# Attention fold factor made on TensorE, LayerNorm weights moved, ScalarE's order changed, in a decoder layer on eight cores

**Trace summary.** The page is one execution under the profiler, slowest core; times in us unless marked ns, Lnnn a source line. Parts: engine busy times, 40 slices in busy tenths (PEclk is TensorE's granted clock), DMA queues, the critical chain, the costliest instruction groups (busy, mean ns, idle before and its releaser), DMA issues.

```text
span 2044.2 us, 35005 instructions; the slowest of 8 cores (2020.4 to 2044.2 us)
## 1 busy us (share of the span) xinstructions
PE 1543.9 (76%) x9320; PEld 724.8 (35%) x9320; DVE 1304.7 (64%) x2612; ACT 1083.7 (53%) x1557; POOL 648.5 (32%) x488
## 2 busy tenths in 40 slices
PE   0797789877986897764667777879977689867887
PEld 0333343443443443442233332333333233323333
DVE  3353566567767664655577775678855688654872
ACT  0043335754484567655346755569865678850340
POOL 1253555245433210532243221332212312123433
PEclk9776768768989898766878888889988799978898
DMA  9865546344544441233356655423453233534631
GB/s 259 236 171 123 151 134 173 114 148 120 148 142 118 111 129 44 60 96 105 121 106 141 134 129 168 134 65 105 134 155 111 78 94 106 156 102 138 209 121 42
DMA packets 152562, 262.21 MB, mean 128 GB/s; under 512 B 27875, under 2 KB 58900, under 8 KB 149046
## 3 DMA queue, kind: packets, MB, share of 16 engines
q1 hardware_dynamic: 142118, 237.67, 38.2%
q0 software_dynamic: 9680, 18.12, 6.1%
q10 hardware_dynamic: 576, 4.19, 0.7%
HBM read 230.14 MB, written 47.91 MB: 136 GB/s over the span
## 4 chain that ended last, share of the span: by engine, by line
PE 40%; DVE 29%; issue 15%; DMA 6%; ACT 6%; DVEq 1%; POOL 1%; SPq 1%; ACTq 0%; POOLq 0%
PE PP L888 35%; DVE OACC L1528 6%; DVE ARENA L1525 6%; DVE ARENA L1531 5%; DVE ARENA L1528 5%; PE PP L892 4%; ACT ARENA L1327 2%; DMA KT<-w_ada 2%; DMA ARENA<-wd_s 2%; DVE ARENA L1807 2%; ACT SP L1327 1%; ACT ES L1327 1%; ACT WT L1327 1%; DVE FA L1525 1%; DVE ARENA L1534 1%
## 5 line engine op out<-in xcount | busy, mean ns | idle before, releaser
L888 PE MATMUL PP<-ARENA 128*128 128x512 bf16 (+5 forms) x4176 | 978.5, 387 | 196.2 <-DVE ARENA L1528 59.6
L2052 POOL TENSOR_TENSOR ARENA<-ARENA 128x512 f32<-128x512 f32 (+3 forms) x286 | 439.9, 1541 | 982.0 <-DVE ARENA L1525 404.4
L888 PEld LDWEIGHTS PP<-ARENA 128*128 128x128 bf16 (+2 forms) x4176 | 402.2, 104 | 725.2 <-issue 453.5
L1327 ACT ACTIVATE ES<-PP 128x1024 f32<-128x1024 f32 (+3 forms) x320 | 286.0, 894 | 327.9 <-PE PP L892 204.8
L1327 ACT ACTIVATE ARENA<-ARENA 128x512 f32<-128x512 f32 (+2 forms) x394 | 221.4, 562 | 338.6 <-DVE ARENA L1809 211.5
L1327 ACT ACTIVATE WT<-PP 128x1024 bf16<-128x1024 f32 (+3 forms) x320 | 285.5, 892 | 24.9 <-PE PP L892 23.9
L1327 ACT ACTIVATE SP<-ES 128x1024 bf16<-128x1024 f32 (+3 forms) x320 | 297.4, 929 | 0.1
L1528 DVE TENSOR_TENSOR OACC<-OACC,FA 128x512 f32<-128x512 f32 (+3 forms) x304 | 226.1, 744 | 31.8 <-DVE FA L1525 0.3
L888 PE MATMUL PP<-QT,KT 64*128 64x512 bf16 (+3 forms) x640 | 131.4, 394 | 129.0 <-ACT WT L1327 127.7
L1528 DVE TENSOR_TENSOR OACC<-OACC,PP 128x512 f32<-128x512 f32 (+3 forms) x304 | 183.5, 604 | 33.0 <-DVE OACC L1528 1.8
L892 PE MATMUL PP<-SP,CBF 128*128 128x512 bf16 (+3 forms) x640 | 194.1, 389 | 6.8 <-ACT SP L1327 6.1
(11 more groups left out here) (109 smaller groups left out, 1129.4 us busy)
## 6 DMA issues: line engine op xcount, KB each, us to landing
ARENA<-wd_s SPq DMA_DIRECT2D x132, 256.0 KB, 3.2
ARENA<-wg_s SPq DMA_DIRECT2D x66, 256.0 KB, 2.7
ARENA<-wu_s SPq DMA_DIRECT2D x66, 256.0 KB, 2.7
ARENA<-w_ada SPq DMA_DIRECT2D x64, 256.0 KB, 4.0
ARENA<-xt SPq DMA_DIRECT2D x48, 256.0 KB, 3.8
ARENA<-w_down SPq DMA_DIRECT2D x44, 256.0 KB, 3.5
h_s<-ARENA SPq DMA_DIRECT2D x72, 128.0 KB, 3.5
ARENA<-wtm_s SPq DMA_DIRECT2D x9, 1024.0 KB, 6.6
```

Source lines behind the costliest of these rows:

```text
L888: return e.matmul(out, lhsT=lhsT, rhs=rhs, start=start, stop=stop)
L1327: return e.activation(out=out, in_=in_, func=func, bias=bias, scale=scale)
L2052: return e.tensor_tensor(out=out, in0=in0, in1=in1, op=op)
```

**Starting point.**

| | before |
|---|---|
| median of 3 runs, us | 2036.4 |
| lowest and highest, us | 2027.8, 2067.7 |
| profiled execution, its own time, us | 2046.1 |
| its span, slowest core, us | 2044.2 |
| spans of the eight cores, us | 2020.4 to 2044.2 |
| TensorE matmul busy | 1543.9 us (76%) |
| VectorE busy | 1304.7 us (64%) |
| ScalarE busy | 1083.7 us (53%) |
| GpSimd busy | 648.5 us (32%) |
| chain of waits, by engine | TensorE 40%, VectorE 29%, no wait seen ("issue") 15%, DMA 6%, ScalarE 6% |

**Task.**

```python
def layer_norm(x, g, b):
    xc = x - mean(x)
    return xc * rsqrt(mean(xc * xc) + LN_EPS) * g + b

# stick-breaking attention, per block of queries
z = einsum('bhqd,bhkd->bhqk', q, k) * scale
log_beta = log_sigmoid(z)
log_one_minus = where(causal, log_sigmoid(-z), 0.0)
tail = cumsum(log_one_minus, reverse=True) - log_one_minus
w = where(causal, exp(log_beta + tail), 0.0)
o = einsum('bhqk,bhkd->bhqd', w, v)

x = layer_norm(ALPHA * x + (1 + gate_a) * mixer(h), ln1_g, ln1_b)
h = x * (1 + scale_f) + shift_f
x = layer_norm(ALPHA * x + (1 + gate_f) * conv_glu(h), ln2_g, ln2_b)
```

**Patch.**

1. The 65th column of V holds -1 in place of 1. After the products of a unit with an earlier block, TensorE adds 1 to those columns in PSUM by one more matmul a head (all -1 weights against a column with one -1), so PSUM holds `1 - sum`. VectorE multiplies OACC by it straight from PSUM: two instructions in place of three, and tile FA is gone. The small fold of the halo (`hv`) adds 1 to the negated sum.
2. The first norm's weights are multiplied into the modulation of the feed-forward input, in three 128 x 8 instructions. `dX` and `hX` no longer wait for GpSimd's weights and `hN` is gone. GpSimd applies the weights to the rows later, at `dX` of kc = 7, for the residual alone.
3. The planner's numbers differ, among them the lags in ScalarE's order: rstd of the first norm `dR` 0.96 to 7, `eA` 0 to 4, `g2` 1.5 to 3.026, `he` 0.5 to 2.575; the estimate for a unit is 1.815 in place of 1.396, and the pause ahead of `dX` 9.532 in place of 16.9.
4. `tm` waits for the converted input at every fourth tile also outside `R`.

```diff
-UNIT_US = 1.396
+UNIT_US = 1.815
 HOLD_US = {
-    "tm": 1.61, ... "eG": 2.395, ... "fm": 0.98, "x": 1.498, ...}
+    "tm": 1.369, ... "eG": 4.08, ... "fm": 1.333, "x": 1.773, ...}
 ACT_LAG = {
-    "sr": 3.0, "g2": 1.5, "g4": 1.05, "g13": 0.0, "eA": 0.0, "dR": 0.96, "fR": 0.902, "he": 0.5, "hw": 0.196}
+    "sr": 3.0, "g2": 3.026, "g4": 1.25, "g13": 0.5, "eA": 4.0, "dR": 7, "fR": 0.902, "he": 2.575, "hw": 0.617}
 DVE_LAG = {
-    "srm": 6.166, "hc": 0.925, ... "g14": 0.0, "dN": 0.15, ... "dS": 0.0, ...
+    "srm": 2.316, "hc": 0.786, ... "g14": 0.5, "dN": 1, ... "dS": 0.5, ...
-SP_LAG = {'unit': 6.354, 'hc': 0.035, 'hl': 0.5, 'pr': 0.965, 'fW': 0.5, 'dK': 1.035}
+SP_LAG = {'unit': 5.782, 'hc': 0.035, 'hl': 1.035, 'pr': 0.965, 'fW': 0.5, 'dK': 0.224}
 PAUSE_US = {
-    "dT": 6.0, "dO": 12.0, "hn": 2.0, "hv": 0.909, "dX": 16.9, ...}
+    "dT": 6.0, "dO": 12.0, "hn": 1.4, "hv": 0.909, "dX": 9.532, ...}
@@ TensorE: av, tm, dX @@
             for h in range(2):
                 for q in range(un.nq):
-                    i = mm(PO2[:, h, q * 65:(q + 1) * 65], WT[:, h, q * 128:(q + 1) * 128],
-                           VA[:, un.kb, 2 * un.hp + h, :], True, True)
+                    i = e.matmul(PO2[:, h, q * 65:(q + 1) * 65], lhsT=WT[:, h, q * 128:(q + 1) * 128],
+                                 rhs=VA[:, un.kb, 2 * un.hp + h, :], start=q == 0, stop=True, skip_group_check=True)
+            if un.kb > 0:
+                for h in range(2):
+                    left = PO2[:, h, 0:un.nq * 65].rearrange("p (q x) -> p q x", x=65)[:, :, 64]
+                    i = more(left, NEG1, NEGU[:, 127:128].to_broadcast([P, un.nq]))
             i.then_inc(sm["c_av"], 1)
...
+            elif j % 4 == 0:
+                wait_converted(e, 3 * t + j // 4)
...
-                e.wait_ge(sm["s_gb"], 2 * (LN_IX[("dS", t, j)] + 1))
+                e.wait_ge(sm["s_ap"], 2 * (LN_IX[("dS", t, j)] + 1))
@@ VectorE: iteration, hF @@
                 else:
-                    F = FA[:, :, 0:un.nq]
-                    vts(F, po[:, :, :, 64], -1.0, 1.0, ALU.mult, ALU.add).then_inc(sm["c_m"], 1)
+                    left = po[:, :, :, 64].unsqueeze(3).to_broadcast([P, 2, un.nq, 64])
+                    vtt(oa, oa, left, ALU.mult).then_inc(sm["c_m"], 1)
                     e.wait_ge(sm["c_m"], k0 + 1)
-                    vtt(oa, oa, F.unsqueeze(3).to_broadcast([P, 2, un.nq, 64]), ALU.mult).then_inc(sm["c_m"], 1)
-                    e.wait_ge(sm["c_m"], k0 + 2)
                     vtt(oa, oa, po[:, :, :, 0:64], ALU.add).then_inc(sm["c_m"], 1)
...
         def hF():
+            for c in (6, 7, 8, 9):
+                own_done(("mg", c))
+            vtt(LNB, LNB, MODP[:, 32:40], ALU.mult).then_inc(sm["mod2"], 1)
+            e.wait_ge(sm["mod2"], 1)
+            vtt(MODP[:, 24:32], MODP[:, 24:32], LNB, ALU.add).then_inc(sm["mod2"], 1)
+            vtt(MODP[:, 32:40], MODP[:, 32:40], LNG, ALU.mult).then_inc(sm["mod2"], 1)
@@ GpSimd @@
-        def hN():
-            e.wait_ge(sm["hfd"], 16)
-            ptt(UH, UH, LN1G[0:32, :], ALU.mult).then_inc(sm["hfp"], 1)
-            e.wait_ge(sm["hfp"], 1)
-            ptt(UH, UH, LN1B[0:32, :], ALU.add).then_inc(sm["hfp"], 1)
...
-                e.memset(VA[:, 8:32, :, 64], 1.0).then_inc(sm["su_pool"], 1)
+                e.memset(VA[:, 8:32, :, 64], -1.0).then_inc(sm["su_pool"], 1)
...
-            elif k == "dN":
-                ln_gain(("dS",) + arg[1:], LN1G, LN1B)
+            elif k == "dX" and arg[2] == 7:
+                e.wait_ge(full[B[arg]], K[arg] + 1)
+                for j in range(4):
+                    ln_gain(("dS", arg[1], j), LN1G, LN1B)
```

More of the change, by code:

```diff
@@ L44 @@
 HOLD_US = {
-    "tm": 1.61, "R": 7.5, "hr": 7.5, "hz": 4.165, "u": 3.255, "cb": 3.5, "qb": 4.0, "eG": 2.395, "eU": 2.125,
-    "fm": 0.98, "x": 1.498, "dO": 1.4}
+    "tm": 1.369, "R": 7.5, "hr": 7.5, "hz": 4.165, "u": 3.255, "cb": 3.5, "qb": 4.0, "eG": 4.08, "eU": 2.125,
+    "fm": 1.333, "x": 1.773, "dO": 1.4}
 ACT_LAG = {
-    "sr": 3.0, "g2": 1.5, "g4": 1.05, "g13": 0.0, "eA": 0.0, "dR": 0.96, "fR": 0.902, "he": 0.5, "hw": 0.196}
+    "sr": 3.0, "g2": 3.026, "g4": 1.25, "g13": 0.5, "eA": 4.0, "dR": 7, "fR": 0.902, "he": 2.575, "hw": 0.617}
 DVE_LAG = {
-    "srm": 6.166, "hc": 0.925, "g5": 0.0, "g12": 0.0, "g14": 0.0, "dN": 0.15, "fN": 0.575, "dS": 0.0, "fS": 0.0,
+    "srm": 2.316, "hc": 0.786, "g5": 0.0, "g12": 0.0, "g14": 0.5, "dN": 1, "fN": 0.575, "dS": 0.5, "fS": 0.0,
     "eM": 0.0, "fU": 0.0}
 POOL_LAG = {'dN': 0.0, 'fN': 0.0, 'eA': 0.0, 'hc': 0.0, 'pr': 0.0}
-SP_LAG = {'unit': 6.354, 'hc': 0.035, 'hl': 0.5, 'pr': 0.965, 'fW': 0.5, 'dK': 1.035}
+SP_LAG = {'unit': 5.782, 'hc': 0.035, 'hl': 1.035, 'pr': 0.965, 'fW': 0.5, 'dK': 0.224}
 PAUSE_US = {
-    "dT": 6.0, "dO": 12.0, "hn": 2.0, "hv": 0.909, "dX": 16.9, "hT": 12.0, "hX": 8.5, "fD": 0.41}
+    "dT": 6.0, "dO": 12.0, "hn": 1.4, "hv": 0.909, "dX": 9.532, "hT": 12.0, "hX": 8.5, "fD": 0.41}
 STEP_W = {
-    "fm": 1.15, "tm": 0.865, "hfm": 0.623, "hr": 1.495, "dT": 0.0, "dO": 0.93, "dX": 1.088, "eG": 0.91, "eU": 0.93,
-    "fD": 0.65, "hz": 0.52, "hn": 0.233, "hv": 0.0, "hT": 0.0, "hO": 1.0, "hX": 0.3, "hG": 0.25, "mg": 0.4,
-    "sw": 0.5}
+    "fm": 1.15, "tm": 0.865, "hfm": 0.61, "hr": 1.271, "dT": 0.0, "dO": 0.93, "dX": 1.088, "eG": 0.91, "eU": 0.93,
+    "fD": 0.655, "hz": 0.52, "hn": 0.268, "hv": 0.0, "hT": 0.0, "hO": 1.2, "hX": 0.3, "hG": 0.675, "mg": 0.296,
+    "sw": 0.375}
 class Unit:
@@ L76 @@
 for _u in UNITS:
-    CM_END.append((CM_END[-1] if CM_END else 0) + (1 if _u.kb == 0 else 3))
+    CM_END.append((CM_END[-1] if CM_END else 0) + (1 if _u.kb == 0 else 2))
 LAST_OF = {u.f: n for n, u in enumerate(UNITS) if u.last}
@@ L552 @@
         LN_IX[_s[1]] = len(LN_IX)
-for _items, _kind in ((ACT_ITEMS, "R"), (DVE_ITEMS, "N"), (POOL_ITEMS, "N")):
+for _items, _kind in ((ACT_ITEMS, "R"), (DVE_ITEMS, "N")):
     assert list(LN_IX) == [(s[0][0] + "S",) + s[1:] for k, s in _items if k == "S" and s[0] in ("d" + _kind, "f" + _kind)]
+GB_IX = {}
+for _k, _s in POOL_ITEMS:
+    if _k == "S" and _s[0] == "fN":
+        GB_IX[("fS",) + _s[1:]] = len(GB_IX)
+    if _k == "S" and _s[0] == "dX" and _s[2] == 7:
+        for _j in range(4):
+            GB_IX[("dS", _s[1], _j)] = len(GB_IX)
 LN_PREV = {}
@@ L686, in build_program @@
     GQH = sb("GQH", [P, 2, 32], F32)
-    FA = sb("FA", [P, 2, 4], F32)
     FS = sb("FS", [P, 8], F32)
@@ L696, in build_program @@
     BADA = SMALL[:, S_BADA:S_BADA + 48]
+    LNG, LNB = BADA[:, 16:24], BADA[:, 40:48]
     SEL1, SEL0 = SMALL[:, S_SEL:S_SEL + 1], SMALL[:, S_SEL + 1:S_SEL + 2]
@@ L846, in build_program @@
          "ld_wd0", "ld_wd1", "ld_wd2", "ld_wd3", "st_o0", "st_o1", "st_o2", "st_o3", "st_o4", "st_o5", "st_fm0", "st_fm1", "st_fm2", "st_tm", "lb_fm0", "lb_fm1", "lb_fm2", "lb_tm", "ld_wk", "ld_gain",
-         "hl", "hn", "hm", "hfd", "hfa", "hfp", "st_onh", "ld_onh"])
+         "hl", "hn", "hm", "hfd", "hfa", "st_onh", "ld_onh"])
     sm = {n: nc.alloc_semaphore(n) for n in sem_names}
@@ L1268, in hX @@
             key = ("hX",)
-            e.wait_ge(sm["hfp"], 2)
+            e.wait_ge(sm["hfd"], 16)
             bank = bank_free(key)
@@ L1840, in dX @@
             bank = is_full(key)
-            if t == 0:
-                for c in (6, 7, 8, 9):
-                    own_done(("mg", c))
+            e.wait_ge(sm["mod2"], 3)
             vts(H2T[:, kc, :], bank[:, :], MODP[:, 32 + kc:33 + kc], MODP[:, 24 + kc:25 + kc], ALU.mult,
@@ L1897, in fU @@
                 r = (4 * t + j) % NTK
-                e.wait_ge(sm["s_gb"], 2 * (LN_IX[("dS", t, j)] + 1))
+                e.wait_ge(sm["s_gb"], 2 * (GB_IX[("dS", t, j)] + 1))
                 h = slice(hf * 512, (hf + 1) * 512)
@@ L1919, in hv @@
             own_done(("hv", u - 1))
-            vts(HST[:, 0:2], po[:, :, 64], -1.0, 1.0, ALU.mult, ALU.add).then_inc(sm["hm"], 1)
+            vts(HST[:, 0:2], po[:, :, 64], 1.0, None, ALU.add).then_inc(sm["hm"], 1)
             e.wait_ge(sm["hm"], 2 * u - 1)
@@ L2136, in ln_gain @@
         def ln_gain(st, g, b):
-            x, j = LN_IX[st], (4 * st[1] + st[2]) % NTK
+            x, j = GB_IX[st], (4 * st[1] + st[2]) % NTK
             if x == 0:
                 e.wait_ge(sm["ld_gain"], 64)
-            e.wait_ge(sm["s_ap"], 2 * (x + 1))
+            e.wait_ge(sm["s_ap"], 2 * (LN_IX[st] + 1))
             ptt(TK[j], TK[j], g, ALU.mult).then_inc(sm["s_gb"], 1)
@@ L2176, in gpsimd_program @@
                     e.wait_ge(sm["cv_p"], 8)
-                    e.memset(VA[:, 0:8, :, 64], 1.0).then_inc(sm["su_pool"], 1)
+                    e.memset(VA[:, 0:8, :, 64], -1.0).then_inc(sm["su_pool"], 1)
             elif k == "cvh":
@@ L2197, in gpsimd_program @@
                 eA(*arg[1:])
-            elif k == "hN":
-                hN()
             for f in FM_ISSUE.get(arg, []):
@@ L2411, in store_out @@
         def store_out(t, j):
-            e.wait_ge(sm["s_gb"], 2 * (LN_IX[("fS", t, j)] + 1))
```

(3 more changed lines are left out.)

**Outcome.** The edit saved 3.9% of the run time.

The changed kernel took 1953.9 us (median of 4 runs, 1950.2 to 1957.6) against 2034.6 for the kernel before; the ratio is 0.9614, 95% interval 0.9575 to 0.9653. That is 78 us or 3.9% faster, where 38 us were forecast. In some executions of several kernels the cores of one die show a lower granted clock and take some per cent longer; the medians include these, the ratios leave them out.

The account below looks back on a forecast made before the run. Up to about 1830 us, no one engine but in-order queues waiting for each other bound the kernel. Fold 10 to 15, ScalarE's order 27 and weights 6 made some 45 us off 2036, less a few for reordering: 1998 us, range 1965 to 2030.

Parts of the forecast that it names:

- the fold of attention: Attention's fold: VectorE time leaving the path, 25 to 40 us, against small matmuls, 20 us; net 10 to 15 us faster.
- TensorE's small matmuls: Attention's fold: 608 matmuls of at most four columns, some 0.1 us each, 60 us on TensorE, 20 us on the path.
- VectorE's first instruction: Attention's fold: dropping it, 304 times at 0.27 us, frees up to 80 us of VectorE, 25 to 40 us on the path.
- The moved norm weights: First norm, GpSimd's weights ahead of the transposes: 2 us saved for each of three groups, 6 us; later pass costs little.
- ScalarE's later rstd: ScalarE's order: stops for a norm row's mean and variance mostly fall into the lag; a quarter of 110 us, 27 us, saved.
- The rest of the new numbers: Planner's order outside rstd: the reordering elsewhere takes a few us off the gain.

**Why the prediction missed.**

The change made the kernel 78 us faster (2034.6 to 1953.9 us, ratio 0.9614); 38 us were forecast, with 1998 us and a range of 1965 to 2030, and the time fell below it. The side was right, the size half of what came.

**The main cause is the fold of attention.** Put alone on the kernel before, the two VectorE instructions with TensorE's small matmuls took 1958.8 us, ratio 0.9643: 73 us. The forecast gave it 10 to 15 us net, and this is the step that failed. (Its own terms, 25 to 40 less 20, make 5 to 20; 10 to 15 is the middle.) One term held, one was too large, and one it lacked:

- *VectorE's first instruction, priced at 25 to 40 us of its 80 us.* This held: with one such instruction a unit put back into the changed kernel, its factor still read from PSUM, the time rose by 33 us.
- *What it lacked.* The old multiply took OACC and the factor both from SBUF, and while GpSimd worked it could be held up. Four rows of the kernel before, core 0: the multiply with GpSimd idle, the multiply inside GpSimd's 10.36 us of norm weights from 1026.79, then all multiplies of that shape and all adds, whose second input is in PSUM.

```profile
1008.96 0.69 DVE L1528 TENSOR_TENSOR OACC<-OACC,FA 128x512 f32<-128x512 f32 x1
```

```profile
1026.81 2.88 DVE L1528 TENSOR_TENSOR OACC<-OACC,FA 128x512 f32<-128x512 f32 x1
```

```profile
L1528 DVE TENSOR_TENSOR OACC<-OACC,FA 128x512 f32<-128x512 f32 x208 | 176.7, 850 | 21.8 <-DVE FA L1525 0.3
L1528 DVE TENSOR_TENSOR OACC<-OACC,PP 128x512 f32<-128x512 f32 x208 | 143.0, 688 | 22.7 <-DVE OACC L1528 1.4
```

  Of these 208 multiplies, the 152 during which GpSimd computed nothing took 0.69 us each, without exception; the 56 that overlapped a GpSimd computation took 1.28 on average. (Counted from the timelines of that core.) So SBUF is not slower by itself. The page before already had the sum: means over all sizes of 744 ns for the multiply and 604 for the add, 140 ns, 304 times, 43 us of VectorE. Reading the factor from SBUF again, with nothing else changed, cost 28 us. The forecast counted instructions and never asked why two of the same shape differed.
- *TensorE's small matmuls, priced at 20 us of 60.* Their busy time was sized well (those of four columns 41.5 us, all some 60), but they cost less: some 6 us, by the ratios 0.9889 of the kernel with the whole old fold and 0.9917 of the one with the old reads but with the matmuls, and 10 us without one execution that stands out. The intervals leave 13 us open either way, so this term is the least certain. The forecast let a third of their time count; why less did was not run.

In the changed kernel the three come to 33 + 28 - 6, about the 56 us that the whole old fold cost there. For the 73 us of the fold alone they were not run one by one.

The Trainium skill, SBUF — State Buffer, "Who interferes with whom", says that a VectorE instruction with two SBUF inputs contends with a GpSimd instruction that reads SBUF, and that one with at most one SBUF input, outside the two-port modes, doesn't. This case's traces agree: in two kernels that differ in nothing else, the 128x512 multiply took 782 ns on average from two SBUF tiles and 688 with the factor in PSUM. The rule gives the direction of the 28 us, the run their size.

**The moved norm weights were forecast to save 6 us; they cost 39.** With GpSimd's passes put back where they were, the changed kernel ran at 0.9422 of the kernel before, 1914.6 us, 39 us less than with all three parts; under the old numbers the move cost 41. The step took it that what goes off the wait for the transposes comes back free, and that the passes in their later place cost little. It looked for GpSimd's old place, where attention hid it, and not at the new one: in front of `eA`, the multiply that the feed-forward waits for, in a strict queue. VectorE waited 33.9 us for GpSimd in the changed kernel, 7.9 with the move undone, and nearly a third of the first, 10.89 us, fell in one wait in the last group, where no attention is left to fill it. On core 7 that group took 12 us more than with the move undone. Spread over the stage, one row behind every fourth `eA`, the passes cost 16 us less. The other 23 are not settled; in that kernel VectorE's small additions in SBUF took 38.3 us in all, against 22.3 with the move undone.

**ScalarE's later rstd was forecast at 27 us and gave 24.** With that one lag put back, the ratio was 0.9731. That what stands behind rstd in ScalarE's order comes free held: TensorE's waits for the exponentials fell from 125.0 to 101.6 us. But the way to the 27 did not: most of ScalarE's stop was to fall into the lag, and its wait for the mean and variance stayed at 105.3 and 101.4 us. A quarter of the 110 us was a guess, and that it came near was luck. The sign to read is not ScalarE's wait but who waits behind it.

**The rest of the new numbers**, for which the forecast took a few microseconds off the gain, brought some 23: all of them together 47 us on the new instructions, less the 24 of rstd. Which of them is open; none was run alone.

So, added in this order: fold 73, weights -41, numbers 47. They are steps of one sequence, so that they make the measured 78 is no proof. The fold's price is not the same in every setting (73 alone, 80 with the new numbers, 56 with the moved weights as well), nor is that of the weights (15 with the old fold, 39 to 41 with the new). The traces point to one reason: with the weights moved, GpSimd meets fewer of the old fold's multiplies (under the new numbers 38 of the 208 of 512 columns, against 55 with the weights in their old place). The multiply's rows, first with the weights in their old place and then with them moved:

```profile
L1530 DVE TENSOR_TENSOR OACC<-OACC,FA 128x512 f32<-128x512 f32 (+3 forms) x304 | 234.2, 770 | 32.9 <-DVE FA L1527 1.6
```

```profile
L1538 DVE TENSOR_TENSOR OACC<-OACC,FA 128x512 f32<-128x512 f32 (+3 forms) x304 | 217.0, 714 | 32.0 <-DVE FA L1535 0.5
```

That is 17 us of VectorE beside a difference of 24 us in time (80 less 56); that it makes up the difference is not shown.

Part of the gain may come by the clock. The page of the kernel before is of core 0, with a mean granted clock of 0.838 and 387 ns for a matmul of the largest group, and against it TensorE's busy time falls by 54 us, with 608 matmuls more. Core 5 of the same execution had 0.865, 378 ns and 1503.6 us of TensorE, and against that the changed kernel, with 0.881, 374 ns and 1489.6 us, has 14 us less. The granted clock was higher in every kernel that was faster than the one before; whether that is only a consequence of TensorE waiting less, and what it is worth, was not separated.

**What to carry to other kernels.**

Compare the mean durations of instructions of the same shape: where they differ, look whether another engine is at work beside the long ones. A change of where an operand lies (PSUM in place of SBUF) can be worth as much as taking an instruction out. Price added work by the instruction that it delays and not by its engine's share of the chain: 60 us of TensorE cost some 6 to 10 here. And when work is put off in a strict queue, look at what comes behind its new place; these passes hid behind attention in the old one and cost 39 us in the new.

**What the runs showed of the hardware.**

A VectorE instruction that reads only SBUF can take as long as a pass of GpSimd, however small it is. In the changed kernel one of 16 columns took 2.37 us and one of 30 columns 2.19 beside a block of GpSimd passes of some 2.4 us each, and 0.23 and 0.25 right behind the block; in the same block, two of 128x512 with a PSUM input took 1.47 together. Not every small one is caught: another of 16 columns took 0.22 inside the block. This fits a lock held for the whole of a GpSimd instruction: the length of the stop is GpSimd's, not VectorE's. The Trainium skill states such an exclusive hold in the same section, SBUF — State Buffer, "Who interferes with whom", and the stops of 2.2 to 2.4 us agree with it.

For the same 128x512 f32 two-input operation GpSimd took 1.27 us and VectorE 0.69. The Trainium skill, GPSIMD Engine Reference, "Engine selection", puts GpSimd at about twice as slow there, and the trace agrees (1.8 times).
